# Splitting the first weight and activation loads of an eight-core decoder kernel into smaller pieces

### Which function is being tuned?

```python
def rms_norm(x, g):
    xf = x.astype(jnp.float32)
    y = xf * lax.rsqrt(jnp.mean(xf * xf, axis=-1, keepdims=True) + EPS)
    return (y * g.astype(jnp.float32)).astype(x.dtype)
...
    for i in range(N_A_LAYERS):
        z = rms_norm(x, norm_a[i]) @ w_in_a[i]
        u, gp, qm, gm = jnp.split(z, [POOL_W, 2 * POOL_W, 2 * POOL_W + MEM_W], axis=-1)
        u_ext = jnp.concatenate([pool_prefix[i].astype(u.dtype), u], axis=1)
        yp = pool_mixer(u_ext, pos, pool_mix_w[i], pool_scale[i]) * jax.nn.silu(gp)
        ym = memory_branch(qm, gm, mem_q_norm[i], mem_k[i], mem_v[i])
        x = x + jnp.concatenate([yp, ym], axis=-1) @ w_out_a[i]
```

### What does the change do?

The first halves of the slabs `aq0`, `aq1` and `au0` (256 KB each) become two pieces of 128 KB each; the second halves stay whole. The first quarter of x (two chunks, 408 KB) becomes two loads of one chunk. That makes 14 loads of these tensors in place of 10, and four more semaphores. ScalarE and VectorE split each piece by itself, so each has three more weight instructions. TensorE takes the chunk 0 of all three slabs, then chunk 1 of all three, then chunks 2 and 3; `au0` thus enters before chunk 1 of `aq0`. The keep-warm matmuls go from 28 to 22.

```diff
--- before.py
+++ after.py
@@ -59,8 +59,8 @@
 XB = [0] + [KV0 + at for at in KVB]
 MB = [0, P]
 FIRST_SLABS, LATER = ("aq0", "aq1", "au0"), ("au0", "am0")
-FIRST_PARTS = [("aq0", 0), ("aq1", 0), ("aq0", 1), ("aq1", 1), ("au0", 0), ("au0", 1), ("aq0", 2), ("aq1", 2), ("aq0", 3), ("aq1", 3),
-               ("au0", 2), ("au0", 3)]
+FIRST_PARTS = [(name, *part) for part in ((0, 1), (1, 2), (2, 4)) for name in FIRST_SLABS]
+FIRST_PARTS += [("aq0", 4, 6), ("aq1", 4, 6), ("aq0", 6, 8), ("aq1", 6, 8), ("au0", 4, 8)]
 RAW_SLOTS, SPLIT_SLOTS, AHEAD, HEAD_SLOTS = 4, 3, 3, 3
 
 TABLES = {}
@@ -106,7 +106,7 @@
 
 
 STEPS = """
-KW 28 | P aq0 | P aq1 | SQ 2 | SQ 3 | P au0 | XM 0 | XM 1
+KW 22 | P aq0 | P aq1 | SQ 2 | SQ 3 | P au0 | XM 0 | XM 1
 P am0 | SX x | XM 2 | XM 3
 P m00 | RB rx | HS aq0 | EV au0 | EV am0
 P m01 | HS aq1 | HX aq0
@@ -332,11 +332,11 @@
         high_in, low_in = sem("high_in"), sem("low_in")
         tables_in, masks_in, early_in, mix_in, state_in, cache_in, window_in = (
             sem(n) for n in ("tables_in", "masks_in", "early_in", "mix_in", "state_in", "cache_in", "window_in"))
-        mem_in, x_in = sems("mem_in", 4), sems("x_in", 4)
+        mem_in, x_in = sems("mem_in", 4), sems("x_in", 5)
         rows_in, row_squares = sem("rows_in"), sem("row_squares")
         mem_done, key_squares, key_sums, key_rstd, keys_in, values_in = (
             sem(n) for n in ("mem_done", "key_squares", "key_sums", "key_rstd", "keys_in", "values_in"))
-        gains_in, first_in, first_high, first_low = sem("gains_in"), sems("first_in", 6), sem("first_high"), sem("first_low")
+        gains_in, first_in, first_high, first_low = sem("gains_in"), sems("first_in", 9), sem("first_high"), sem("first_low")
         consts_in = sem("consts_in")
         xm_high, xm_low, xa_high, xa_low = (sem(n) for n in ("xm_high", "xm_low", "xa_high", "xa_low"))
         xkv_high, xkv_low, xb_high, xb_low = (sem(n) for n in ("xkv_high", "xkv_low", "xb_high", "xb_low"))
@@ -360,6 +360,8 @@
         SS_BLOCKS = {"mem": MB, "x": XB, "0": KVB}
 
         HALVES = (slice(0, KC // 2), slice(KC // 2, KC))
+        WEIGHT_PIECES = (slice(0, 2), slice(2, 4), slice(4, 8))
+        X_PIECES = (slice(0, 1), slice(1, 2), slice(2, 4), slice(4, 6), slice(6, 8))
 
         def loads(s):
 
@@ -464,24 +466,27 @@
             gains, early = TABLES["head_mk"][0], TABLES["pscale"][0]
 
             def load_x(q):
-                two = slice(2 * q, 2 * q + 2)
-                dma(x[:, two], io["x"][:, two]).then_inc(x_in[q], 16)
+                dma(x[:, X_PIECES[q]], io["x"][:, X_PIECES[q]]).then_inc(x_in[q], 16)
 
             dma(tables[:, 0:gains], io["tables"][:, 0:gains]).then_inc(gains_in, 16)
 
-            def load_half(s, h):
-                dma(raw[:, s, HALVES[h]], io["w"][s, :, HALVES[h]]).then_inc(first_in[3 * h + s], 16)
-
-            load_half(0, 0)
+            def load_piece(s, h):
+                dma(raw[:, s, WEIGHT_PIECES[h]], io["w"][s, :, WEIGHT_PIECES[h]]).then_inc(first_in[3 * h + s], 16)
+
+            load_piece(0, 0)
             load_x(0)
-            load_half(1, 0)
+            load_piece(1, 0)
             load_x(1)
-            load_half(2, 0)
-            load_half(0, 1)
+            load_piece(2, 0)
+            load_piece(0, 1)
+            load_piece(1, 1)
             load_x(2)
-            load_half(1, 1)
+            load_piece(2, 1)
+            load_piece(0, 2)
             load_x(3)
-            load_half(2, 1)
+            load_piece(1, 2)
+            load_x(4)
+            load_piece(2, 2)
             dma(tables[:, gains:early], io["tables"][:, gains:early]).then_inc(early_in, 16)
             load_slab(3)
 
@@ -596,7 +601,9 @@
                 for i, kc in list(enumerate(order))[part]:
                     if name in FIRSTS:
                         wait_moving(name, kc)
-                    if name in FIRST_SLABS and kc == HALVES[1].start:
+                    if name in FIRST_SLABS and kc == WEIGHT_PIECES[1].start:
+                        pe.wait_ge(first_low, 3 + s + 1)
+                    if name in FIRST_SLABS and kc == WEIGHT_PIECES[2].start:
                         pe.wait_ge(low_in, s + 1)
                     for ws, xs in PASSES:
                         last = mm(bank[:, 0:n], slabs[:, s % SPLIT_SLOTS, ws, kc, :], src[:, xs, kc, col:col + n],
@@ -798,8 +805,8 @@
                 elif kind == "PA":
                     project(name, slice(0, PART))
                 elif kind == "P" and name == FIRST_SLABS[0]:
-                    for first, q in FIRST_PARTS:
-                        project(first, slice(2 * q, 2 * q + 2))
+                    for first, begin, end in FIRST_PARTS:
+                        project(first, slice(begin, end))
                 elif kind == "P" and name not in FIRST_SLABS:
                     project(name, slice(PART if ("PA", name) in STEPS else 0, KC))
                 elif kind in ("SX", "XS"):
@@ -858,10 +865,10 @@
                 for kc in (2 * pair, 2 * pair + 1):
                     f(x_m[:, 0, kc, :], memx[:, kc, :], ACT.Copy).then_inc(xm_high, 1)
 
-            def token_high(pair):
-
-                act.wait_ge(x_in[pair], 16)
-                for kc in (2 * pair, 2 * pair + 1):
+            def token_high(q):
+
+                act.wait_ge(x_in[q], 16)
+                for kc in range(X_PIECES[q].start, X_PIECES[q].stop):
                     split_high(x_a, x[:, kc, :], tb("gain_a"), kc, xa_high)
 
             def token_squares(pair):
@@ -985,21 +992,25 @@
             f(total[:, 0, 0:1], ones[:, 0:1], ACT.Exp)
             act.wait_ge(gains_in, 16)
 
-            def half_high(s, h):
+            def piece_high(s, h):
 
                 act.wait_ge(first_in[3 * h + s], 16)
-                f(slabs[:, s, 0, HALVES[h]], raw[:, s, HALVES[h]], ACT.Copy).then_inc(high_in if h else first_high, 1)
-
-            half_high(0, 0)
+                f(slabs[:, s, 0, WEIGHT_PIECES[h]], raw[:, s, WEIGHT_PIECES[h]], ACT.Copy).then_inc(high_in if h == 2 else first_high, 1)
+
+            piece_high(0, 0)
             token_high(0)
-            half_high(1, 0)
+            piece_high(1, 0)
             token_high(1)
-            half_high(2, 0)
-            half_high(0, 1)
+            piece_high(2, 0)
+            piece_high(0, 1)
+            piece_high(1, 1)
             token_high(2)
-            half_high(1, 1)
+            piece_high(2, 1)
+            piece_high(0, 2)
             token_high(3)
-            half_high(2, 1)
+            piece_high(1, 2)
+            token_high(4)
+            piece_high(2, 2)
             token_squares(0)
             token_squares(1)
             high(3)
@@ -1317,9 +1328,9 @@
                 o, n = int(name[2]), width(name)
                 ve.tensor_tensor(x[:, o, at:NX], bank[:, 0:n], x[:, o, at:NX], ALU.add).then_inc(ring.free[b], 1)
 
-            def token_rest(pair):
-
-                for kc in (2 * pair, 2 * pair + 1):
+            def token_rest(q):
+
+                for kc in range(X_PIECES[q].start, X_PIECES[q].stop):
                     dve.wait_ge(xa_high, kc + 1)
                     split_rest(x_a, x[:, kc, :], tb("gain_a"), kc, xa_low)
 
@@ -1344,22 +1355,26 @@
             ve.memset(qbd_w[:, :, :], 0.0).then_inc(qbd_zero, 1)
             dve.wait_ge(gains_in, 16)
 
-            def half_rest(s, h):
-
-                dve.wait_ge(high_in if h else first_high, s + 1)
-                ve.tensor_tensor(slabs[:, s, 1, HALVES[h]], raw[:, s, HALVES[h]], slabs[:, s, 0, HALVES[h]].bitcast(F32), ALU.subtract)\
-                    .then_inc(low_in if h else first_low, 1)
-
-            half_rest(0, 0)
+            def piece_rest(s, h):
+
+                dve.wait_ge(high_in if h == 2 else first_high, s + 1 + (3 if h == 1 else 0))
+                ve.tensor_tensor(slabs[:, s, 1, WEIGHT_PIECES[h]], raw[:, s, WEIGHT_PIECES[h]],
+                                 slabs[:, s, 0, WEIGHT_PIECES[h]].bitcast(F32), ALU.subtract).then_inc(low_in if h == 2 else first_low, 1)
+
+            piece_rest(0, 0)
             token_rest(0)
-            half_rest(1, 0)
+            piece_rest(1, 0)
             token_rest(1)
-            half_rest(2, 0)
-            half_rest(0, 1)
+            piece_rest(2, 0)
+            piece_rest(0, 1)
+            piece_rest(1, 1)
             token_rest(2)
-            half_rest(1, 1)
+            piece_rest(2, 1)
+            piece_rest(0, 2)
             token_rest(3)
-            half_rest(2, 1)
+            piece_rest(1, 2)
+            token_rest(4)
+            piece_rest(2, 2)
             add_squares(1)
 
             def attention_tables():
```

### Where does the old version spend its time?

One profiled execution on the slowest core, in us unless ns is written; L12 is line 12 of the kernel. 1 busy time (PEld: TensorE's weight loads), 2 busy tenths in 40 slices (PEclk: granted clock), 3 DMA queues, 4 the chain that ended last, 5 costly groups with the idle time before them and its releaser, 6 DMA issues.

```text
span 297.4 us, 5239 instructions; the slowest of 8 cores (295.2 to 297.4 us)
## 1 busy us (share of the span) xinstructions
PE 289.6 (97%) x1978; PEld 265.4 (89%) x1978; DVE 195.3 (66%) x386; ACT 151.2 (51%) x315; POOL 89.6 (30%) x95
## 2 busy tenths in 40 slices
PE   8999899999999999999999999999999999999996
PEld 8899789899888997779999999898899888898995
DVE  0768754877869557674655569658587798875651
ACT  2779463456633363335434633647746666763420
POOL 0000341738892020001122164036960551121000
DMA  5998995292223622304323322444224224242491
GB/s 96 310 286 269 282 290 226 61 360 93 73 71 120 209 97 71 142 3 142 138 86 132 141 73 71 143 145 139 72 73 142 74 71 143 71 144 73 125 262 56
DMA packets 14969, 41.41 MB, mean 139 GB/s; under 512 B 3000, under 2 KB 4800, under 8 KB 14816
## 3 DMA queue, kind: packets, MB, share of 16 engines
q1 hardware_dynamic: 14944, 41.07, 42.9%
HBM read 38.57 MB, written 2.75 MB: 139 GB/s over the span
## 4 chain that ended last, share of the span: by engine, by line
PE 74%; DVE 10%; POOL 5%; issue 5%; DMA 3%; ACT 2%; SPq 1%; DVEq 0%; POOLq 0%; ACTq 0%
PE ps_z L602 51%; PE ps_s L567 4%; PE ps_v L754 3%; PE ps_s L698 3%; DMA x_sb<-x 3%; PE ps_h L602 2%; PE ps_t L721 2%; PE ps_t L629 1%; PE ps_t L717 1%; DVE slabs_sb L1081 1%; DVE split_b_sb L1091 1%; DVE slabs_sb L1086 1%; POOL head_r_sb L1461 1%; PE ps_t L760 1%; POOL rstd_t_sb L1461 1%
## 5 line engine op out<-in xcount | busy, mean ns | idle before, releaser
L602 PE MATMUL ps_z<-split_a_sb,slabs_sb 128*128 128x392 f32 (+2 forms) x624 | 107.9, 329 | 0.8 <-DVE split_a_sb L1312 0.6
L602 PEld LDWEIGHTS ps_z<-split_a_sb,slabs_sb 128*128 128x128 f32 x624 | 101.9, 188 | 4.3 <-issue 2.3
L602 PE MATMUL ps_z<-split_b_sb,slabs_sb 128*128 128x264 f32 (+1 forms) x576 | 85.2, 306 | 0.6 <-DVE split_b_sb L1091 0.6
L602 PEld LDWEIGHTS ps_z<-split_b_sb,slabs_sb 128*128 128x128 f32 x576 | 81.8, 188 | 3.4 <-issue 2.3
L1081 DVE TENSOR_TENSOR slabs_sb<-raw_sb,slabs_sb 128x1024 fp32r<-128x1024 f32 x49 | 60.5, 1235 | 25.1 <-ACT slabs_sb L846 25.0
L846 ACT ACTIVATE slabs_sb<-raw_sb 128x1024 fp32r<-128x1024 f32 x49 | 51.6, 1054 | 22.9 <-PE ps_z L602 9.7
L567 PE MATMUL ps_s<-slabs_sb,split_b_sb 128*128 128x512 f32 x96 | 23.6, 397 | 0.0
L854 ACT ACTIVATE split_a_sb<-x_sb,tables_sb 128x408 fp32r<-128x408 f32 (+1 forms) x16 | 9.6, 627 | 21.9 <-DVE x_sb L1318 19.0
L567 PEld LDWEIGHTS ps_s<-slabs_sb,split_b_sb 128*128 128x128 f32 x96 | 17.5, 188 | 3.5
L908 ACT ACTIVATE turned_sb<-gate_sb 128x392 f32<-128x392 f32 (+1 forms) x16 | 7.6, 478 | 25.1 <-DVE gate_sb L1157 25.1
L1461 POOL TENSOR_TENSOR rq_b_sb<-rq_b_sb,power_sb 128x6 f32<-128x6 f32 x8 | 10.6, 1328 | 26.7 <-DVE rq_b_sb L1177 26.7
(11 more groups left out here) (188 smaller groups left out, 387.6 us busy)
## 6 DMA issues: line engine op xcount, KB each, us to landing
raw_sb<-w SPq DMA_DIRECT2D x57, 512.0 KB, 3.4
x_sb<-x SPq DMA_DIRECT2D x4, 408.0 KB, 8.8
raw_sb<-w SPq DMA_DIRECT2D x6, 256.0 KB, 8.9
y<-x_sb SPq DMA_DIRECT2D x8, 132.0 KB
gate_sb<-memx SPq DMA_DIRECT2D x4, 256.0 KB, 10.2
attn_sb<-mem_rows SPq DMA_DIRECT2D x1, 1024.0 KB, 7.3
mixw_sb<-mix SPq DMA_DIRECT2D x1, 896.0 KB, 7.0
km_s_sb<-mem_ks SPq DMA_DIRECT2D x1, 512.0 KB, 10.3
```

What stands on the lines that cost most here:

```text
L602: last = mm(bank[:, 0:n], slabs[:, s % SPLIT_SLOTS, ws, kc, :], src[:, xs, kc, col:col + n], start=(i == 0 and ws + xs == 0), stop=(i == K ...
```

### How long did it take before?

| | kernel before |
|---|---|
| time, median of 3 runs | 299.72 us (299.15 to 302.3) |
| profiled execution | 299.21 us, span 297.4 us on its slowest core (the cores 295.2 to 297.4) |
| TensorE matmuls busy | 289.6 us (97%) |
| VectorE / ScalarE / GpSimd busy | 195.3 us (66%) / 151.2 us (51%) / 89.6 us (30%) |
| granted TensorE clock | 1.0 on seven cores, 0.999 on one |
| moved by DMA | 41.41 MB, mean 139 GB/s |

### What happened to the run time?

The edit hardly moved the run time (+0.38%).

The changed kernel takes 300.97 us (median), the kernel before 299.72 us; the ratio is 1.0038 with a 95% interval of 1.0024 to 1.0053. So the change costs about 1.1 us. Medians are of all runs; ratios and mean spans leave out the few runs in which a whole group of four cores ran at a lower clock, so a ratio isn't the quotient of two medians. The mean over all eight cores of their spans, over 19 runs of after and 23 of before (those timed beside the first four experiments), went from 296.41 to 297.07 us (+0.67, give or take 0.17).

What follows compares the result with a forecast made beforehand. TensorE, busy 97% of the span, was taken to bound the kernel; the earlier start would be lost at slab 3 and the token norm, summing to 0 us plus 0 to 0.5 us. Forecast 299.5 us, between 298.6 and 300.5 us.

Steps and rivals of the forecast that it cites:

- a term of 0 to 0.5 us: At slab 3's load: it lands later because of four more loads with smaller packets, an estimated 0 to 0.5 us.
- the forecast's own sum: At 33 us, the token norm: 0 us of gain plus 0 to 0.5 us for slab 3 landing later; work behind unchanged.
- what takes the earlier start back: Behind the projections: am0 needs slab 3, leaving at most 0.6 us of lead; the token norm chain starts no earlier.
- real work would start about 1.3 us sooner: TensorE's front: a half-size first piece and one chunk of x start real work at about 8.5 us, not 9.87.
- the three projections would end about 1 us sooner: TensorE's front: the projections end about 1 us sooner than 23.66 us, though chunks 2 to 7 hardly come sooner.
- only because the load lands then: Slab 3 on ScalarE: its start at 20.75 us was put down to its load alone.
- half clock in the front stage: Front stage: fewer keep-warm matmuls and TensorE waits could halve the clock, about 302 us; 0.02 for slower by over 1%.

Runs made afterwards that it cites:

- the first four experiments: Kernel after with 28 keep-warm matmuls: 301.15 us; kernel before with 14 loads by rows: 300.66; weight pieces alone, 22 keep-warm: 300.03; split of x alone: 299.72.

### Why was the prediction wrong: a term of 0 to 0.5 us was really 0.6 to 1.4 us?

**The main cause.** Splitting the early pieces made the one queue bring the data of the front later. From 10 to 14 us a core got 291 GB/s instead of 369 (mean of eight cores) from DMA engines that were fully busy both times, and 3000 KB had come at 15.40 us instead of 14.24. So the last quarter of x reached ScalarE at 17.62 us instead of 16.29, slab 3 started at 20.89 us instead of 20.26, and the mean core span grew by 0.67 us. The pieces do it and not the shorter keep-warm: with 28 keep-warm matmuls put back the time was 301.15 us. The split of x has to be among them: with the first quarter of x whole again and all else as changed, the time was 300.03 us and the mean span that of the kernel before (-0.08 us). Alone, that split cost 0.26 us of mean span, and the weight pieces alone cost nothing (-0.08 us with 22 keep-warm matmuls, -0.05 us with 28). More loads cost time without any short run as well: the old pieces split by rows into 14 loads took 300.66 us against 299.70 (+0.97 us of mean span), and four loads of 2 KB that nothing reads added 0.45 us of mean span, though the slowest core came no later. All five kernels with 14 loads passed 3000 KB at 15.3 to 15.7 us, all those with 10 to 13 loads at 14.2 to 14.9 us.

**Wrong: the size of the delay of slab 3.** The forecast held that behind the first pieces the data would come hardly sooner, and put the delay of slab 3 by four more loads with smaller packets at 0 to 0.5 us; it gave no row for that figure. The data came later, not just hardly sooner. Slab 3 started 0.63 us later in the mean, and 1.1 us later when the latest core of each profile is taken (22.12 against 20.99 us); from the slowest core before to the slowest core after it is 1.37 us (20.75 to 22.12). What set it was not slab 3's own load: on seven of eight cores it started 3.14 us after the last quarter of x, the time of the ScalarE work between the two. Nor was it the packet size there: the delay arose among packets of the old sizes. The stated time of 299.5 us also lay below the forecast's own sum, which gives 299.7 to 300.2 us.

**Half right: what takes the earlier start back.** The forecast said that real work would start about 1.3 us sooner, that the three projections would end about 1 us sooner, and that nothing of this would be left behind slab 3 and the token norm. The start came 1.0 us sooner in the mean (8.67 instead of 9.69 us). But `am0`, which follows the projections, started 0.38 us later in the mean (23.65 instead of 23.27 us), since TensorE waited for parts of x on the way (2.3 us on the slowest core). On that core nothing of the lead was left. That slab 3 starts as it does "only because the load lands then" was read from one core and is not so on most: it also waits until TensorE has done with `aq0`, whose place it takes, and in the kernel before that wait ended last on six of eight cores. So an earlier TensorE can bring the chain forward. On core 3, whose data came in time, slab 3 started 0.66 us sooner (18.93 instead of 19.59 us) and the span fell from 295.5 to 294.8 us.

**Wrong: working with one core where the slowest of eight counts.** The forecast took the chain of one core. The neighbours 0 and 1, 2 and 3, and so on seem to compete: over the runs of the kernel before, the spans of two such neighbours vary against each other (correlations of -0.28 to -0.55), and so they do in two other sets of runs (all eight values between -0.26 and -0.62). The other 24 pairings average 0.02, though single ones reach from -0.53 to 0.57 over these 23 runs. The later core of a pair is at 297.09 us in the mean before and at 298.10 after (+1.0), the earlier one at 295.72 and 296.05 (+0.3). The time goes by the later one. The Trainium skill's page "HBM Reference", Specifications, says that the two cores of a domain share its bandwidth; these correlations agree.

**Half right: the clock.** The forecast named half clock in the front stage as the likelier way to a slower kernel, at 302 us. With 22 keep-warm matmuls alone it did become three times as frequent (31% of core runs against 9.5% on that chip). There it doesn't show in the time (ratio 1.0009, from 0.9982 to 1.0036), but it isn't free: the mean span grew by 0.22 us (give or take 0.20), and on the slowest core the 18 matmuls with the fall took 5.04 us instead of the 3.92 us of a core without, ahead of slab 3. In the profile after, two late cores had it later, at 36 to 40 us, where 12 matmuls took 4.60 us instead of 3.00, and there 1.6 us are lost. In 9 of 19 runs the slowest core was one with a fall, in 1 of 23 before. Without such cores the slowest core of a run went from 297.77 to 298.48 us in the mean (+0.71 of the 1.14 us by which the mean time grew). How much of the other 0.43 us is the price of the clock is not separated, because the cores with late data are also those that idle. Putting 28 keep-warm matmuls back did not help (301.15 us).

**Open.** Why busy DMA engines deliver less once the pieces are split was not shown, and so the count of loads is not proved to be what does it in the change. The price doesn't add up: three more loads (the weight pieces) cost nothing, one more (the split of x) 0.26 us, both together 0.67 us, four more in other ways 0.45 to 0.97 us; and the four loads by rows cover 64 rows each, which is a change of its own. Twelve loads of 2 KB cost 2.55 us of mean span (four cores of a third chip, with a clock of 0.981 to 0.995 in both kernels), but there issuing them left the DMA engines idle for a fifth of the time from 4 to 10 us, which the change did not. Late arrivals for a second reason, as on core 5 after, where ScalarE waited 3.96 us for a later slab, were not studied apart.

### What carries over to other kernels?

Where one queue is saturated from the first microseconds on, a smaller first piece can buy an earlier start with a later last piece. Find the instruction that the rest of the kernel hangs on at a fixed distance (here slab 3 on ScalarE, 276 us ahead of the end) and judge a change by when that one starts. Then list all that it waits for, on every core and not on one: its load, the engine that must free its buffer, and the work ahead of it in its own engine. An earlier start pays only on cores where the engine that frees the buffer comes last. Count loads as well as bytes, but measure each split by itself and together with the others: here one more load cost between nothing and 0.25 us, and the parts did not add up. And look at the late core of each pair, not at the mean.

### What was not expected of the hardware?

- DMA engines with the same share of busy time moved 369 GB/s a core from 10 to 14 us in the kernel before and 291 in the kernel after. Packets of the same 2048 bytes took 100 ns before and 148 ns after (those that start from 12 to 14 us). A full share doesn't say how much is moved.
- Twelve loads of 2 KB delayed 3000 KB of other loads in the same queue by 2.3 to 3 us (17.25 us against 14.24 and 14.92 on two other chips). Each keeps the issuing queue for 0.45 us, and the DMA engines were busy for 80% of the time from 4 to 10 us instead of 98%. The Trainium skill's page "DMA: Bandwidth & Descriptors", Anatomy of one DMA, describes a fixed cost of about 2.0 us for a DMA, measured on another path, that is mostly waiting for completion; here the part of a tiny load that others in the queue pay was 0.1 to 0.2 us (0.45 us for four, 2.55 us for twelve).
- In the kernel before, the rate was 217 GB/s while the loads of the front were being issued (4 us to 9.7 us) and 404 GB/s in the 3 us after; in the kernel with 12 tiny loads 196 and 216.
- A stretch of half clock in the first projections doesn't show behind slab 3 (276.1 us from there to the end with it, 275.8 without). It shows ahead of it, with 5.04 us instead of 3.92 for 18 matmuls. At 36 to 40 us it costs its full 1.6 us behind slab 3.
